# Second block's scanned states: turned back by the phase on GpSimd instead of VectorE, with four schedule steps for it instead of two

### What is the reference?

```python
bu_re = jnp.einsum('blgh,gph->blgp', u, B_re)
bu_im = jnp.einsum('blgh,gph->blgp', u, B_im)
...
# s_t = a * s_{t-1} + b_t, with a = ab_re + i ab_im, a complex number for each group and state
_, _, s_re, s_im = lax.associative_scan(combine, (a_re, a_im, b_re, b_im), axis=1)
y = (jnp.einsum('blgp,ghp->blgh', s_re, C_re)
     - jnp.einsum('blgp,ghp->blgh', s_im, C_im)
     + D_skip * u)
```

### What does the change do?

The complex multiplication after the scan is issued to GpSimd. A new semaphore leads from GpSimd to TensorE. The next phase table is loaded behind it on the same engine. Between the scan's handoff and TensorE's wait lie four steps; two lay there before. A job has 18 steps instead of 14.

```diff
-    for key in (..., "pool_to_dve"):
+    for key in (..., "pool_to_dve", "pool_to_pe"):
...
                 ve.drain()
+            scanned = j.give("to_pool", "dve", j.drained())
             yield
-            if me == "dve":
-                cmul(a3(wr), a3(wi), er, ei, a3(sr), a3(si), a3(sx), a3(sy))
-            used = j.give("to_pool", "dve", j.drained())
-            if n < 14:
-                j.take("to_pool", "pool", used)
-                if me == "pool":
-                    load_turns(n + 2)
-            yield from j.hand("to_pe", "dve", "pe", j.drained())
+            j.take("to_pool", "pool", scanned)
+            if me == "pool":
+                ins = cmul(a3(wr), a3(wi), er, ei, a3(sr), a3(si), a3(sx), a3(sy), on=po)
+            turned_back = j.give("pool_to_pe", "pool", po.drain() if me == "pool" else None)
+            if n < 14 and me == "pool":
+                load_turns(n + 2)
+            yield
+            yield
+            yield
+            j.take("pool_to_pe", "pe", turned_back)
```

More of the change, by code:

```diff
@@ L237, in build_program @@
     S = {}
-    for key in ("to_act", "to_pe", "to_pool", "act_to_dve", "act_to_pe", "pe_to_dve", "pe_to_act", "pool_to_dve"):
+    for key in ("to_act", "to_pe", "to_pool", "act_to_dve", "act_to_pe", "pe_to_dve", "pe_to_act", "pool_to_dve", "pool_to_pe"):
         S[key] = sem(key)
```

### Where does the old version spend its time?

The page is one execution under the profiler, slowest core; times in us unless marked ns, Lnnn a source line. Parts: engine busy times, 40 slices in busy tenths (PEclk is TensorE's granted clock), DMA queues, the critical chain, the costliest instruction groups (busy, mean ns, idle before and its releaser), DMA issues.

```text
span 2895.9 us, 48152 instructions
## 1 busy us (share of the span) xinstructions
PE 2638.6 (91%) x20558; PEld 2562.6 (88%) x20558; DVE 1894.7 (65%) x2584; ACT 1123.3 (39%) x1381; POOL 201.2 (7%) x172
## 2 busy tenths in 40 slices
PE   2399898898899999899999999999898888889999
PEld 2389898897899999899999999999888777789999
DVE  7864466666576666578975556654568877777563
ACT  2122245554433343335443344444333443434432
POOL 0000000000000000000265620000000000000000
PEclk7699799999999999899999999999999999999999
DMA  8775444443677777377766665554364333345454
GB/s 346 293 260 200 155 153 153 148 152 109 219 268 268 278 280 250 131 263 275 240 212 217 216 208 189 178 186 162 130 207 154 121 132 126 127 158 171 166 199 146
DMA packets 243350, 568.12 MB, mean 196 GB/s; under 512 B 11168, under 2 KB 15264, under 8 KB 230720
## 3 DMA queue, kind: packets, MB, share of 16 engines
q1 hardware_dynamic: 233664, 530.31, 53.0%
q0 software_dynamic: 9472, 34.74, 3.3%
HBM read 550.85 MB, written 14.16 MB: 195 GB/s over the span
## 4 chain that ended last, share of the span: by engine, by line
PE 71%; DVE 15%; DVEq 5%; DMA 3%; ACT 3%; issue 2%; PEldq 0%; POOL 0%; PEld 0%; SPq 0%; ACTq 0%
PE pair L1564 63%; DVE wlo L1122 4%; DVE wraw L1099 2%; ACT whi L1117 2%; DMA wraw<-ada_wT_dram 1%; PE pair L1570 1%; DMA wraw<-w_in_dram 1%; PE bank L403 1%; DVEq L1015 1%; PE pair L1557 1%; DVEq L841 1%; DVEq L315 1%; PE bank L339 1%; DVE sx L1013 1%; DVE si L1023 1%
## 5 line engine op out<-in xcount | busy, mean ns | idle before, releaser
L1122 DVE TENSOR_TENSOR wlo<-wraw,whi 128x1024 fp32r<-128x1024 f32 x809 | 1001.5, 1252 | 833.6 <-ACT whi L1117 812.4
L1117 ACT ACTIVATE whi<-wraw 128x1024 fp32r<-128x1024 f32 x809 | 842.7, 1056 | 1526.5 <-PE pair L1564 941.3
L1564 PE MATMUL pair<-h_hi,whi 128*128 128x256 f32 x4128 | 1202.5, 291 | 107.2 <-DVE wlo L1122 91.6
L1564 PE MATMUL pair<-h_lo,whi 128*128 128x256 f32 x4128 | 1186.4, 287 | 0.0
L1564 PE MATMUL pair<-h_hi,wlo 128*128 128x256 f32 x4128 | 1185.1, 287 | 0.0
L1564 PEld LDWEIGHTS pair<-h_hi,whi 128*128 128x128 f32 x4128 | 812.1, 197 | 129.4 <-issue 123.1
L1564 PEld LDWEIGHTS pair<-h_lo,whi 128*128 128x128 f32 x4128 | 812.2, 197 | 0.7
L1564 PEld LDWEIGHTS pair<-h_hi,wlo 128*128 128x128 f32 x4128 | 811.0, 196 | 0.0
L1099 DVE SCALAR_TENSOR_TENSOR wraw<-wraw,cb 128x2048 f32<-128x2048 f32 x96 | 218.7, 2287 | 23.7 <-DMA wraw<-ada_wT_dram 22.4
L1564 PE MATMUL pair<-hid_hi,whi 128*128 128x256 f32 x768 | 218.5, 284 | 0.0
L1564 PE MATMUL pair<-hid_lo,whi 128*128 128x256 f32 x768 | 217.3, 283 | 0.0
(11 more groups left out here) (400 smaller groups left out, 3151.3 us busy)
## 6 DMA issues: line engine op xcount, KB each, us to landing
wraw<-w_in_dram SPq DMA_DIRECT2D x172, 1024.0 KB, 5.2
wraw<-ada_wT_dram SPq DMA_DIRECT2D x96, 1024.0 KB, 5.3
wraw<-ffn_up_dram SPq DMA_DIRECT2D x96, 1024.0 KB, 5.1
wraw<-ffn_down_dram SPq DMA_DIRECT2D x48, 1024.0 KB, 5.1
wraw<-w_out_dram SPq DMA_DIRECT2D x32, 1024.0 KB, 5.0
wraw<-proj_a_dram SPq DMA_DIRECT2D x16, 1024.0 KB, 6.6
wraw<-proj_b_dram SPq DMA_DIRECT2D x16, 1024.0 KB, 6.1
turns_scratch<-turned POOLq DMA_DIRECT2D x16, 512.0 KB, 6.1
```

The costliest lines, as they stand in the source:

```text
L1117: sc.activation(whi[:, r, 0:w], wraw[:, z % RAW, 1024 * half:1024 * half + w], ACT.Copy).then_inc(hi_ready, 1)
L1122: ve.tensor_tensor(wlo[:, z % RAW, half, 0:w], wraw[:, z % RAW, 1024 * half:1024 * half + w], whi[:, r, 0:w].bitcast(F32), ALU.subtract).t ...
L1564: ins = te.matmul(pair[:, o, :], w[:, at_w + o * P:at_w + (o + 1) * P], x, start=(k == 0 and o % 2 == 0 and t == 0), stop=(k == last and t ...
```

### What were the times without the change?

| what | before |
|---|---|
| time, median of 3 runs | 2896.77 us (2896.57 to 2899.2) |
| the profiled execution: time / span | 2897.64 us / 2895.9 us |
| TensorE busy | 2638.6 us (91% of the span) |
| VectorE busy | 1894.7 us (65%) |
| ScalarE busy | 1123.3 us (39%) |
| GpSimd busy | 201.2 us (7%) |
| TensorE busy, 2140 to 2705 us (the state-space jobs' stretch) | 495.75 us of 565 |
| VectorE busy, 2140 to 2705 us | 424.46 us |
| line 1122 on VectorE, mean, 2140 to 2705 us | 1224 ns |
| line 1122 on VectorE, mean, 1480 to 1720 us (GpSimd makes its tables) | 1413 ns |
| chain that ended last | PE 71%, DVE 15%, DVEq 5%, DMA 3%, ACT 3% |

### What was expected?

TensorE, busy 496 of 565 us in the second block's state-space jobs, was taken as the bound. Output-matmul waits gain 26 us, attention's waits 5, slower VectorE and shared steps cost 5: about 25 us, 2872 us, range 2850 to 2896.

### Did it help?

New time over old: 1.0074, so slower.

| what | before | after |
|---|---|---|
| time, median | 2897.98 us (2896.57 to 2899.91) | 2919.05 us (2918.84 to 2922.91) |
| ratio to before | 1 | 1.0074 (95%: 1.0061 to 1.0087) |
| the profiled execution's span | 2895.9 us | 2916.7 us |
| VectorE busy, whole span | 1894.7 us | 1900.2 us |
| GpSimd busy, whole span | 201.2 us | 369.3 us |

The change made the kernel slower by 21 us, 0.74%. VectorE gave away six operations in each of 16 rounds and was busy 5 us longer, not 66 us shorter.

A forecast was written before the change was run, and what follows sets the result against it.

The forecast's parts named there:

- the price of the hold-up: Second block's state-space jobs: VectorE slower beside GpSimd (line 1122 at 1.41 instead of 1.22 us), with shared steps, costs about 5 us.
- What VectorE would be rid of: Turn back on VectorE: six 128x512 operations, some 4.1 us, 16 times, 66 us in all; with drains about 80 us.
- shared steps: Schedule steps that now share a unit, 18 steps over 16 or 17 units; within the 5 us taken back.
- The waits that would remain: TensorE before the output matmuls of line 1039: about 1 us each, 16 us of 42, so about 26 us gained.
- The length on TensorE's path: The turn back on GpSimd is about 5 us longer and TensorE's output matmuls still wait for it; the schedule pays.
- The attention's waits: Shorter waits for the attention's VectorE work give perhaps 5 us.
- GpSimd's duration: The six operations moved to GpSimd take 9.9 us together, as they did there in the kernel before.
- The adverse case of 14 us: Contention stretches GpSimd's six operations to 14 us, and VectorE's; 16 turns wait about 4 us longer: 2912 us; slower 0.15.
- The schedule: Between scan and output matmuls, four steps (about 3.7 units) replace two (about 2.4): TensorE asks about 5 us later.

### Why was the prediction wrong?

Slower by 21 us, where 25 us faster was predicted. The cause is GpSimd's turn back, in two parts of like size, against a gain of 29 us from the schedule: its reads hold VectorE up (31 us), and its length keeps TensorE waiting (35 us). The step that failed first is the price of the hold-up, which the prediction put at about 5 us. In one series beside the same runs of before:

| what the kernel does | time | difference |
|---|---|---|
| before: VectorE turns, two steps | 2899.8 us | |
| VectorE turns, four steps | 2871.1 us | -29 |
| nobody turns, four steps | 2845.4 us | -26 |
| GpSimd turns beside VectorE, nobody uses the result | 2876.7 us | +31 over nobody turns |
| TensorE waits for a GpSimd that only writes, about as long | 2880.1 us | +35 over nobody turns |
| the change: GpSimd turns, TensorE waits | 1.0074 of before, 2921 us by it | +76 over nobody turns |

The two parts make 66 of the 76 us. The rest belongs to both together and was not separated. Between the profiled executions of the change and of the kernel in which nobody turns lie 73 us. TensorE's listed waits from 2140 to 2735 us make 52 of them (89.5 instead of 37.3). Another 18 us are TensorE's own busy time over the span (2642.0 instead of 2624.0 us), with a mean granted clock of 0.93 instead of 0.97 of full speed in that stretch. The prediction priced no such loss.

- **What VectorE would be rid of.** The prediction took 66 us of operations, with drains 80, off VectorE. They went, but the weight residues, VectorE's operation on each unit of weights, grew from 1224 to 1605 ns, 53 us in 138 calls, and attention's small operations grew as well, so that VectorE's busy time over the span rose from 1894.7 to 1900.2 us. This is the step that failed first. The operations alone were sized well: with nobody turning, VectorE was busy 1832.1 us, 63 less than before. The prediction had seen residues at 1413 ns beside GpSimd and priced them, with shared steps, at about 5 us. Measured with GpSimd's turn done beside VectorE and used by nobody, the hold-up cost 31 us. Two things had been overlooked. In the stretch of the 1413 ns VectorE had mostly waited for ScalarE before a residue began (1.5 to 1.7 us idle ahead of most residues from 1599 to 1632 us of the kernel before). A longer residue there only shortened the next wait, and TensorE was busy all of these 32 us:

```profile
1599.06 1.93 DVE L1122 TENSOR_TENSOR wlo<-wraw,whi 128x1024 fp32r<-128x1024 f32 x1 [1.51 <-ACT whi L1117]
1601.94 1.23 DVE L1122 TENSOR_TENSOR wlo<-wraw,whi 128x1024 fp32r<-128x1024 f32 x1 [0.95 <-ACT whi L1117]
```

And in the changed kernel GpSimd starts at the very moment when VectorE leaves the scan for the next residue (both at 2406.07 us in one round). In all 16 rounds that residue took 2.34 to 2.38 us, and attention work behind it met GpSimd's reads as well.

- **The waits that would remain.** The prediction expected TensorE to wait about 1 us before the output matmuls in each round, 16 us of 42. There remained 35.7 us in 9 waits of 4 us. With GpSimd only writing for 10.5 us and the residues back at 1223 ns, 21.8 us of such waits were left, and the kernel took 35 us more than without a turn. The length on TensorE's path was seen and undersized. That kernel took 2880.1 us, 20 under before and near the 2872 predicted. With the reads it is 2921 us: on top of the length, the hold-up costs 41 us.
- **The attention's waits.** Shorter waits of TensorE for the softmax, VectorE's work, were expected; they grew from 18.5 to 34.9 us. The softmax work and the residues ahead of it are VectorE operations that GpSimd holds up: the same waits were 19.7 us when nobody turned, 36.2 when GpSimd turned for nobody, and 18.3 when GpSimd only wrote.
- **GpSimd's duration.** 9.9 us were read from the table building; 10.5 were measured. That row was good. But the prediction made the turn about 5 us longer by counting VectorE's drains and not GpSimd's. From the first operation's start to the last one's end it took 4.2 us on VectorE and 11.0 in the mean on GpSimd (9.1 to 12.6), 6.9 us more. The adverse case of 14 us did not come about, though the time came out on its side: VectorE's operations stretched more than GpSimd's. Nor does that case add up: 16 waits of 4 us on top of 2872 us make 2936, not 2912.
- **The schedule.** That TensorE asks later, and that something like 26 us would come of it, held only with VectorE's turn: with four steps and VectorE still turning, the kernel took 2871.1 us, 29 us under before. The prediction expected this gain with GpSimd's turn. With it, the old two steps took 2961.6 us, so the four are worth some 40 us there, but they do not cover what GpSimd's turn costs.

The Trainium skill, page "SBUF — State Buffer", section "Who interferes with whom", says that a VectorE instruction with two SBUF inputs contends with a GpSimd instruction that reads SBUF, and not with one that only writes it. The traces agree: 1605 ns beside GpSimd's multiplications, 1223 ns beside its writes. The same page of the Trainium skill, section "Summary: rules for kernel authors", says that the second of two such instructions to be issued is blocked until the first has finished. That fits a residue of 2.37 us beside GpSimd's turn, which is its usual 1.22 us and nearly one GpSimd operation of 1.29.

The Trainium skill, page "GPSIMD Engine Reference", section "Engine selection", puts elementwise operations with two inputs at about twice as slow on GpSimd. That fits the first operation of each turn, a multiplication of 128x512: 1.25 to 1.30 us on GpSimd, and 0.68 us (median) on VectorE in the kernel before.

### What carries over to other kernels?

Before work goes to a second engine, look at what the first engine does meanwhile: if the two hold each other up, as here, the moved work comes back as longer neighbours, and a longer operation measured where it had slack says nothing of its price where it has none. Price the hold-up per meeting, not per call, and test the schedule and the move as separate kernels; here one was worth 29 us and the other cost 50. In a schedule of steps over a fixed window, count the units between handoffs, not the steps.

### What did the runs show of the hardware that was not expected?

- An operation of VectorE with two SBUF inputs that met GpSimd's reads grew by up to almost a whole GpSimd operation (1.29 us), a small one as much as a large one: 128x1024 from 1.22 to 2.37 us, 128x2 from 0.16 to 1.22 us. A 128x128 multiplication by a per-partition scalar, with one large input, grew from 0.29 to 1.15 us.
- Operations with one PSUM and one SBUF input did not grow: 0.41 us with GpSimd at work and without.
- GpSimd's 128x512 writes of a constant, 0.52 us each and 20 in each turn, left the residues at 1223 ns (none of 151 over 1.23 us). But some VectorE multiplications by a scalar grew beside these writes, and by more than one write takes: a 128x2 once from 0.17 to 1.94 us, a 128x128 once from 0.29 to 1.72 us.
